# A transformer block chain on one core: modulation rows stored at the sixth weight load, and the last two feed-forward groups written out

## What was changed

The store of a modulation row is issued behind the sixth of the eight loads of the next row, with no wait for its landing there; that wait stands behind the eighth load, ahead of the load of the next bias. The loops over feed-forward groups run over 8 groups, and groups 8 and 9 are written out. In group 9, TensorE turns the last group's product behind its tenth piece (`j == 9`), and ScalarE and VectorE split it behind the eleventh piece that they prepare there (`j == 10`), into buffers of its own (`lastTh`, `lastTl`).

```diff
@@ -208,6 +208,8 @@
     fact = at("fact", [P, TOK, 512], F32, A + 53 * K)
     factTh = at("factTh", [P, 4, SEQ], F32R, A + 45 * K)
     factTl = at("factTl", [P, 4, SEQ], F32R, A + 49 * K)
+    lastTh = at("lastTh", [P, 4, SEQ], F32R, A + 32 * K)
+    lastTl = at("lastTl", [P, 4, SEQ], F32R, A + 36 * K)
 
     qkT2 = at("qkT2", [P, 16, SEQ], F32, A)
     v2 = at("v2", [P, TOK, LRU], F32, A + 16 * K)
@@ -433,7 +435,6 @@
                 pool.wait_ge(sem("modrow"), 2 * a)
                 pool.dma_start(mod_d.rearrange("(a o n) -> a o n", o=1, n=1024)[a - 1],
                                modrow[0:1, :]).then_inc(sem("mod_st"), 16)
-                pool.wait_ge(sem("mod_st"), 16 * a)
 
             for j in range(8):
                 ada_piece(0, j, j < 2)
@@ -442,13 +443,16 @@
             with pool.Fori(1, ADA_SPLITS) as a:
                 for j in range(8):
                     ada_piece(a, j, False)
-                ada_row_out(a)
+                    if j == 5:
+                        ada_row_out(a)
+                pool.wait_ge(sem("mod_st"), 16 * a)
                 ada_row_in(a)
             for k, part in enumerate((0, 1, 3, 4)):
                 with nc.allow_non_contiguous_dma(reason="a column of the modulation for each partition"):
                     pool.dma_start(modT[:, k, :], mod_d[part * D:(part + 1) * D].rearrange("(k p) -> p k", p=P))\
                         .then_inc(sem("modT_in"), 16)
             ada_row_out(ADA_SPLITS)
+            pool.wait_ge(sem("mod_st"), 16 * ADA_SPLITS)
 
             pool.wait_ge(sem("xn_done"), 8 * 3)
             pool.dma_start(x_d, x[:].rearrange("p k n -> p (k n)")).then_inc(sem("x_st"), 16)
@@ -659,8 +663,9 @@
             ffn_fold_hi(3)
 
             def silu(g):
-                act.wait_ge(piece_used, 4 * Q_FFN + 4 if isinstance(g, int) else 12 * g + 4 * Q_FFN)
-                if isinstance(g, int):
+                first = isinstance(g, int) and g == 0
+                act.wait_ge(piece_used, 4 * Q_FFN + 4 if first else 12 * g + 4 * Q_FFN)
+                if first:
                     act.wait_ge(sem("rstd_done"), 3)
                 else:
                     act.wait_ge(sem("ffn_product"), g)
@@ -677,18 +682,24 @@
                 if j == 3:
                     silu(0)
 
-            def ffn_hi(b):
+            def ffn_hi(b, to):
                 act.wait_ge(sem("ffn_tr"), b + 1)
-                nc.scalar.copy(factTh[:], quarters(4)).then_inc(sem("ffn_hi"), 1)
-
-            with act.Fori(0, FF_GROUPS - 1) as b:
+                nc.scalar.copy(to[:], quarters(4)).then_inc(sem("ffn_hi"), 1)
+
+            def ffn_group(b):
                 for j in range(12):
                     gate_up_down(b, j)
                     if j == 1:
-                        ffn_hi(b)
+                        ffn_hi(b, factTh)
                     if j == 3:
                         silu(b + 1)
-            ffn_hi(FF_GROUPS - 1)
+                    if isinstance(b, int) and b == FF_GROUPS - 2 and j == 10:
+                        ffn_hi(b + 1, lastTh)
+
+            with act.Fori(0, FF_GROUPS - 3) as b:
+                ffn_group(b)
+            ffn_group(FF_GROUPS - 3)
+            ffn_group(FF_GROUPS - 2)
             for j in range(5):
                 if j >= 1:
                     act.wait_ge(sem("x_sum"), 4 * (FF_GROUPS - 1) + j + 2)
@@ -1221,15 +1232,14 @@
                                                  ALU.mult, ALU.mult)
                 ins.then_inc(sem("ffn_product"), 1)
 
-            def ffn_lo(b):
+            def ffn_lo(b, to, lead):
                 dve.wait_ge(sem("ffn_hi"), b + 1)
-                V.tensor_tensor(factTl[:], quarters(4), factTh[:].bitcast(F32), ALU.subtract).then_inc(sem("ffn_lo"), 1)
+                V.tensor_tensor(to[:], quarters(4), lead[:].bitcast(F32), ALU.subtract).then_inc(sem("ffn_lo"), 1)
 
             def ffn_down(b, s, used):
 
                 dve.wait_ge(piece_used, used)
-                if not isinstance(b, int):
-                    dve.wait_ge(sem("x_sum"), 4 * b + (s + 2))
+                dve.wait_ge(sem("x_sum"), 4 * b + (s + 2))
                 xc = x[:, :, 512 * s:512 * s + 512]
                 V.tensor_tensor(xc, xc, pair(6 * (s % 2)), ALU.add).then_inc(sem("x_sum"), 1)
 
@@ -1241,24 +1251,28 @@
                     ada_row(0, 6)
                 ada_piece(1, j, 1, False)
             ffn_mul(0)
-            with dve.Fori(0, (FF_GROUPS - 1) // 2) as m:
+            def ffn_group(b, u):
+                for j in range(12):
+                    if j >= 8:
+                        ffn_down(b, j - 8, 12 * b + (4 * Q_FFN + 8 + j + 1))
+                    rest_piece(3 * b + (Q_FFN + 3 + j // 4), j % 4)
+                    if j == 1:
+                        ffn_lo(b, factTl, factTh)
+                    if j == 7:
+                        ffn_mul(b + 1)
+                    if j == 3:
+                        ada_row(b + 1, 4)
+                    if j < 8:
+                        ada_piece(b + 2, j, u, False)
+                    if isinstance(b, int) and b == FF_GROUPS - 2 and j == 10:
+                        ffn_lo(b + 1, lastTl, lastTh)
+
+            with dve.Fori(0, (FF_GROUPS - 3) // 2) as m:
                 for u in range(2):
-                    b = 2 * m + u
-                    for j in range(12):
-                        if j >= 8:
-                            ffn_down(b, j - 8, 12 * b + (4 * Q_FFN + 8 + j + 1))
-                        rest_piece(3 * b + (Q_FFN + 3 + j // 4), j % 4)
-                        if j == 1:
-                            ffn_lo(b)
-                        if j == 7:
-                            ffn_mul(b + 1)
-                        if j == 3:
-                            ada_row(b + 1, 4)
-                        if j < 8:
-                            ada_piece(b + 2, j, u, False)
-            ffn_lo(FF_GROUPS - 1)
+                    ffn_group(2 * m + u, u)
+            for u in range(2):
+                ffn_group(FF_GROUPS - 3 + u, u)
             for j in range(4):
-                dve.wait_ge(sem("x_sum"), 4 * (FF_GROUPS - 1) + j + 2)
                 ffn_down(FF_GROUPS - 1, j, 4 * Q_IN2 - 3 + j)
                 if j < 3:
                     rest_piece(Q_IN2, j)
@@ -1855,7 +1869,8 @@
                     pe.wait_ge(sem("ffn_lo"), b + 1)
                 if s >= 1:
                     pe.wait_ge(sem("x_sum"), 4 * b + (s + 1))
-                down_piece(q, s, 6 * (s % 2), factTh, factTl)
+                last = isinstance(b, int) and b == FF_GROUPS - 1
+                down_piece(q, s, 6 * (s % 2), lastTh if last else factTh, lastTl if last else factTl)
 
             for s in range(4):
                 pe.wait_ge(sem("fold_lo"), FOLD_FFN + s + 1)
@@ -1870,30 +1885,35 @@
                 wide_piece(Q_FFN + 1, s, 2)
             pe.wait_ge(sem("modrow"), 2)
             pe.wait_ge(sem("fold_t"), FOLD_MIX2)
-            with pe.Fori(0, (FF_GROUPS - 1) // 2) as m:
+            def ffn_group(b, u):
+                for j in range(12):
+                    q, s = 3 * b + (Q_FFN + 2 + j // 4), j % 4
+                    if j == 0:
+                        pe.wait_ge(sem("silu"), b + 1)
+                        pe.wait_ge(sem("x_sum"), 4 * b + 1)
+                    if j == 4:
+                        pe.wait_ge(sem("ffn_product"), b + 1)
+                    if j == 8:
+                        pe.wait_ge(sem("silu"), b + 2)
+                    if j < 8:
+                        wide_piece(q, s, 0 if j < 4 else 2)
+                    else:
+                        ffn_down(b, q, s)
+                    if j == 1:
+                        pe.wait_ge(sem("modrow"), 2 * b + 2)
+                        ffn_turn(b)
+                    if j == 2:
+                        pe.wait_ge(sem("ffn_lo"), b + 1)
+                        ada_sum(b + 1, 4, 1 - u)
+                    if isinstance(b, int) and b == FF_GROUPS - 2 and j == 9:
+                        pe.wait_ge(sem("modrow"), 2 * FF_GROUPS)
+                        ffn_turn(b + 1)
+
+            with pe.Fori(0, (FF_GROUPS - 3) // 2) as m:
                 for u in range(2):
-                    b = 2 * m + u
-                    for j in range(12):
-                        q, s = 3 * b + (Q_FFN + 2 + j // 4), j % 4
-                        if j == 0:
-                            pe.wait_ge(sem("silu"), b + 1)
-                            pe.wait_ge(sem("x_sum"), 4 * b + 1)
-                        if j == 4:
-                            pe.wait_ge(sem("ffn_product"), b + 1)
-                        if j == 8:
-                            pe.wait_ge(sem("silu"), b + 2)
-                        if j < 8:
-                            wide_piece(q, s, 0 if j < 4 else 2)
-                        else:
-                            ffn_down(b, q, s)
-                        if j == 1:
-                            pe.wait_ge(sem("modrow"), 2 * b + 2)
-                            ffn_turn(b)
-                        if j == 2:
```

(7 more changed lines are left out.)

## The computation

```python
D_MODEL = 2048; SEQ = 256; D_FF = 5632; N_ADA = 6
# end of the first block
hf = rms_norm(x, g_ffn[layer]) @ w_ffn_in[layer]                  # 2048 -> 2 x 5632
x = x + (jax.nn.silu(hf[..., :D_FF]) * hf[..., D_FF:]) @ w_ffn_out[layer]
...
# start of the second block
sc = jax.nn.silu(c)
mod = sc @ w_ada[l] + b_ada[l]                                    # one row: 2048 -> 6 x 2048
sh1, sc1, ga1, sh2, sc2, ga2 = jnp.split(mod, N_ADA, axis=-1)
h = _rmsnorm(x, g_mix[l]) * (1.0 + sc1[:, None, :]) + sh1[:, None, :]
```

## Where the time went without the edit

| | before |
|---|---|
| time, median of 3 runs | 3528.14 us (3524.77 to 3528.97) |
| the profiled execution's own time | 3524.06 us |
| its span | 3522.5 us |
| PE (TensorE) busy | 3430.8 us, 97% |
| DVE (VectorE) busy | 2235.7 us, 63% |
| ACT (ScalarE) busy | 1399.9 us, 40% |
| POOL (GpSimd) busy | 489.3 us, 14% |
| share of PE in the chain that ended last | 91% |

### Its profile

How to read it: one execution, slowest core, us unless ns; L and a number is a source line. 1 busy time by engine, 2 the same in 40 slices (tenths; PEclk the granted TensorE clock), 3 DMA queues, 4 the chain that set the end, 5 groups by cost and what they waited for, 6 DMA issues and landing times.

```text
span 3522.5 us, 42005 instructions
## 1 busy us (share of the span) xinstructions
PE 3430.8 (97%) x15760; PEld 2828.7 (80%) x15760; DVE 2235.7 (63%) x2049; ACT 1399.9 (40%) x1083; POOL 489.3 (14%) x287
## 2 busy tenths in 40 slices
PE   7999999999999999989998999999999999999997
PEld 6888887887888788778877888888888888888886
DVE  5674545787887887755565494544666655555555
ACT  6334343443333333343454334444333333333332
POOL 2000003300000000100000187663000000000000
PEclk9999999999999999999999999999999999999999
DMA  6555556878887888644444455777666565555552
GB/s 247 187 189 194 181 195 216 299 290 309 314 315 295 310 314 308 239 157 164 153 179 173 168 214 214 239 236 259 233 226 226 197 222 201 202 202 202 199 199 91
DMA packets 149673, 789.04 MB, mean 224 GB/s; under 512 B 14440, under 2 KB 48104, under 8 KB 62404
## 3 DMA queue, kind: packets, MB, share of 16 engines
q1 hardware_dynamic: 86796, 611.14, 47.7%
q0 software_dynamic: 25472, 145.12, 11.2%
q10 hardware_dynamic: 37312, 31.46, 2.8%
HBM read 751.96 MB, written 35.71 MB: 224 GB/s over the span
## 4 chain that ended last, share of the span: by engine, by line
PE 91%; DVE 3%; ACT 3%; issue 2%; DMA 1%; POOL 0%; DVEq 0%; SPq 0%; POOLq 0%; ACTq 0%
PE ps L1651 28%; PE ps L1653 28%; PE ps L1652 28%; PE ps L1679 2%; PE ps L2114 2%; ACT hi L516 2%; PE ps L1823 1%; DVE y L1581 1%; DMA adaraw<-in_w_ada 0%; DVE lo L940 0%; PE ps L1783 0%; PE ps L1760 0%; DVE adaacc L1169 0%; PE ps L1939 0%; ACT gst L526 0%
## 5 line engine op out<-in xcount | busy, mean ns | idle before, releaser
L516 ACT CAST hi<-raw 128x2048 fp32r<-128x2048 f32 x576 | 1099.6, 1910 | 1876.9 <-PE ps L1653 1876.9
L940 DVE TENSOR_TENSOR lo<-raw,hi 128x2048 fp32r<-128x2048 f32 x496 | 1135.9, 2292 | 888.7 <-ACT hi L516 874.8
L1651 PE MATMUL ps<-hi,hTh 128*128 128x512 f32 x3008 | 1191.0, 396 | 3.8 <-DVE hTl L948 3.8
L1653 PE MATMUL ps<-hi,hTl 128*128 128x512 f32 x3008 | 1174.6, 390 | 0.0
L1652 PE MATMUL ps<-lo,hTh 128*128 128x512 f32 x3008 | 1174.0, 390 | 0.0
L1651 PEld LDWEIGHTS ps<-hi,hTh 128*128 128x128 f32 x3008 | 566.6, 188 | 127.1 <-issue 9.5
L1653 PEld LDWEIGHTS ps<-hi,hTl 128*128 128x128 f32 x3008 | 566.0, 188 | 119.1
L1652 PEld LDWEIGHTS ps<-lo,hTh 128*128 128x128 f32 x3008 | 566.7, 188 | 112.9
L1651 PE MATMUL ps<-hi,pactTh 128*128 128x512 f32 x1024 | 403.3, 394 | 7.5 <-DVE pactTl L1574 4.6
L381 POOL TENSOR_TENSOR lo<-raw,hi 128x2048 fp32r<-128x2048 f32 x80 | 372.7, 4660 | 265.7 <-ACT hi L516 265.7
L1652 PE MATMUL ps<-lo,pactTh 128*128 128x512 f32 x1024 | 400.2, 391 | 0.0
(11 more groups left out here) (320 smaller groups left out, 2250.0 us busy)
## 6 DMA issues: line engine op xcount, KB each, us to landing
raw<-in_w_peer SPq DMA_DIRECT2D x256, 1024.0 KB, 4.8
raw<-in_w_ffn SPq DMA_DIRECT2D x132, 1024.0 KB, 6.1
adaraw<-in_w_ada POOLq DMA_DIRECT2D x96, 1024.0 KB, 5.8
raw<-in_w_first SPq DMA_DIRECT2D x88, 1024.0 KB, 4.8
raw<-in_w_second SPq DMA_DIRECT2D x72, 1024.0 KB, 4.8
raw<-in_w_merge SPq DMA_DIRECT2D x28, 1024.0 KB, 6.3
w_scratch<-wst ACTq DMA_DIRECT2D x32, 512.0 KB, 3.3
wc<-w_scratch POOLq DMA_DIRECT2D x32, 512.0 KB, 4.8
```

The costliest lines, as they stand in the source:

```text
L516: nc.scalar.copy(hi[:, s, :], raw[:, s, :]).then_inc(hi_done, 1)
L940: V.tensor_tensor(lo[:, s, :], raw[:, s, :], hi[:, s, :].bitcast(F32), ALU.subtract).then_inc(lo_done, 1)
L1651: T.matmul(out, th[stat], hi[:, s, cut], start=start, stop=False)
L1653: return T.matmul(out, tl[stat], hi[:, s, cut], start=False, stop=stop)
```

## Timing with the edit

The edit hardly moved the run time (-0.27%).

| | before | after |
|---|---|---|
| time, median of 17 runs each | 3527.45 us | 3516.88 us (3513.78 to 3521.12) |
| ratio, 95% interval | | 0.9973 [0.9966, 0.9980] |
| the profiled execution: time, span | 3524.06, 3522.5 us | 3518.37, 3516.8 us |
| PE busy | 3430.8 us, 97% | 3429.7 us, 98% |
| DVE, ACT, POOL busy | 2235.7, 1399.9, 489.3 us | 2236.1, 1399.4, 489.5 us |

The kernel is 10.6 us (0.27%) faster in the medians. The two profiled executions are only 5.7 us apart, and the trace says why. First, the queue of modulation loads in the kernel after: start, duration, engine, line, operation, and in brackets the idle time before and what ended it.

A forecast was written before the change was run, and what follows sets the result against it. TensorE, busy 97% of the span, was taken to set the end. About 4.2 us from the first stop and 6 us from the last sum to 10.2 us, giving 3518 us, range 3512 to 3524 us.

The forecast's parts named there:

- two long stops: Feed-forward part: TensorE stops 4.87 us in the first group and 4.63 us ahead of the last way down.
- The first stop: First feed-forward group: 3.4 of TensorE's 4.87 us wait goes, plus half the slower pace, about 4.2 us.
- slower pace: Small products behind a TensorE stop: about 1.7 us lost per stop, measured at the first, estimated for the second.
- The last stop: Ahead of the last way down: 4.63 us stop; early turn gives back about 4.3 us plus 1.7 us slower pace.
- The way to the other side: Written-out groups or early turn stop TensorE once per group, 6.3 us each, present stops stay: about 3541 us; slower, chance 0.06.

## Afterwards

### Why the prediction held, and where its sizes were off

**The main cause.** The kernel got 10.6 us faster because TensorE, which sets the end, lost one of its two long stops in the feed-forward part and most of the other. With the store of the modulation row moved alone the kernel took 3522.47 us against 3526.69 (ratio 0.9989, interval 0.9980 to 0.9998); with only the last groups written out and the last product turned early it took 3519.57 against 3526.69 (0.9981, 0.9971 to 0.9990). 4.2 and 7.1 us make 11.3, where both together brought 10.6. Writing the groups out without the early turn left the time at 3527.16 us, so it is the turn that counts and not the lost loop.

**What bounds the kernel.** The prediction put the end on TensorE (97% busy). That held: VectorE's, ScalarE's and GpSimd's busy times didn't move by more than 0.5 us, and from the first gate products of the next part to the end both traces need 1976 us. Every microsecond came from TensorE's idle time and from the slower clock behind it.

**The first stop.** Predicted: the next row's first weight load goes about 4 us earlier because GpSimd's queue no longer waits for the store, which takes 3.4 of the 4.87 us off TensorE's stop, plus half of 1.7 us of slower pace, 4.2 us together. The load went 3.7 us earlier against the loads ahead of it, VectorE's wait for it fell from 3.40 to 0.27 us, and the stop from 4.87 to 1.73 us, 3.1 off. The slower pace was the term that was mis-sized: it went whole, not by half. The four products behind the stop took 1.88 us instead of 3.57, at a granted clock of 1.00 instead of 0.50, that is 2.4 GHz instead of 1.2. By the traces this part is 4.8 us; with the store alone the medians gave 4.2. What is left of the stop, 1.4 to 1.7 us in the four profiled executions of kernels that don't hold the queue for the store, is VectorE's own work ahead of the rest of the turned tile.

The store's place doesn't set the size of this stop alone. In the kernel with the last groups written out and the early turn, which waits for the store as before, the stop was 2.5 us and the clock stayed full, though the queue was held for 9.8 us against 6.4: the next row's first load landed 5.1 us behind its issue there, and 7.9 us in the kernel before. The prediction took that landing as fixed. What the moved store brings in the medians rests on the run with it alone, and its interval is wide, 0.7 to 7 us.

**The last stop.** Predicted: the rest of the last turned tile comes within about 0.3 us of TensorE's need, 4.3 us and a slower pace of 1.7 are given back, 6 us together. The rest ended at 1473.71 us and the way down began at 1473.77, with no wait on it in the trace. From the small products that sum a modulation row in group 9 to those in the last way down it is 57.72 us (1421.79 to 1479.51), where it was 63.86 (1421.41 to 1485.27): 6.1 us. With the stop of 4.63 us gone, the slower pace behind it was thus worth about 1.5 us, near the 1.7 that the prediction had taken over from the first stop.

**What the prediction did not have.** It said that TensorE stops only twice in this part. The trace it read and a second one of the same kernel show no other long stop (a wait of 0.9 us for `fact` stands ahead of the first), but it is not so in every execution. In the profiled execution of the changed kernel four groups stopped for a chunk of x, 2.5 us in waits and about 3.7 us in time; in another execution of it two did, 1.0 us. Ten groups stopped so in the eight traces, and in each the seventh modulation load of the row landed 7.9 to 9.8 us behind its issue; in the 62 of groups 0 to 8 that had no such stop it took 5.0 to 8.0 us. Behind the late load come VectorE and the chunk of x that TensorE waits for.

A first suspicion was that the store now standing ahead of the seventh load delays it. The kernel with the store alone moved had no such stop and a median seventh load of 5.8 us, against 6.2 and 5.7 in the two traces of the kernel before; the kernel with the groups written out and the store in its old place had four stops (3.1 us). So that store is not what they need. What decides how late these loads land was not settled, nor whether the written-out groups, which all three traces with such stops have in common, make them more frequent: two other kernels with written-out groups had none. The medians hold whatever it does on balance. That the forecast gain of 10.2 us came so near the measured 10.6 is in part luck, as these stops were not in the sum and the slower pace behind the first stop was set too low.

**The way to the other side.** The prediction's strongest way to a slower kernel was a new stop in each written-out group at the price of the old one, 6.3 us. With the groups alone written out the time was that of before (ratio 1.0000, interval 0.9991 to 1.0009), and the early turn put no wait on TensorE in the trace of the kernel with the turn and the store unmoved.

### What to carry to other kernels

In these traces a small store landed with the transfer queued ahead of it, so look at what stands in front of the store and not at its size; issue the store as soon as its data is ready and wait where its buffer is next written. When a pipeline's last stage is turned, rounded and split with nothing else to do, move that chain under the last pieces of the stage before, into buffers of its own; the price of such a stop is its wait and, if the granted clock fell behind it, the slower products. A pair of traces can differ by more, or less, than the change is worth: compare the same kernel twice before a new wait is put down to the edit.

### What the runs showed of the hardware

In these traces a store of 4 KB landed with the load ahead of it in its queue. In the kernel before, an eighth load was issued at 902.1 us and its store at 902.8; the load's answer is the first line here, the store's the second (us from issue to landing, min, median, max):

```profile
DMA to landing us min/median/max: 8.7/8.7/8.7
...
DMA to landing us min/median/max: 8.6/8.6/8.6
```

So they ended at 910.8 and 911.4 us. Over the looped groups, behind the eighth load the stores take 7.0 to 8.6 us before; behind the sixth, which lands sooner, 4.5 to 7.2 us after:

```profile
DMA to landing us min/median/max: 7.0/7.4/8.6
```

```profile
DMA to landing us min/median/max: 4.5/4.6/7.2
```

(The first is the kernel before, the second the one after.) The Trainium skill, "DMA: Bandwidth & Descriptors", section "Two DMAs through the same engine are not ordered", states that within one queue of one DMA engine the descriptors start in order but are pipelined; the trace agrees, with 0.6 us between the two landings. The same page, section "Anatomy of one DMA — SWDGE (gpsimd) path", puts the fixed part of a DMA on this path at about 2.0 us; no store here landed in under 3.6 us, and where a load stood in front, the landing followed that load.

The clock did not follow the length of the stop alone. The stop of 2.37 us at 650 us has the same length in all eight traces; behind it the granted clock was 0.50 in five of them and 1.00 in three (both of the kernel before, and the one with the last groups only written out), which makes 1.5 us between the two kernels. Behind the first stop in the feed-forward part the products ran at the full clock after 2.5 us of stop (groups written out and early turn, the store unmoved), and at 0.62 of it after 2.2 us (groups only written out, 806.3 to 809.4 us); there the clock had also fallen 10 us earlier, to 0.63 from 796 to 799 us, behind a wait of 2.0 us for `fact`. What else decides it was not settled.

```profile
806.30:809.40 3.10, 3.01 (x5) 0.41 (x5) 2.75 (x3) 0.00 (x0) 0.00 (x0) 0.62 0.82 275
```
